# Other PSUM banks for two convolution units and the output sums, and two low halves on GpSimd

### What does this kernel compute?

```python
h = jnp.concatenate([meta, x], axis=1)
u = rms_norm(h, g_mix[i]) @ w_in[i]
c_b, c_c, c_x, p_in, q, k, v = jnp.split(u, SPLITS, axis=-1)
y_conv = c_b * causal_dwconv(c_c * c_x, w_conv[i])
y_pool = multiscale_pool(p_in, w_pool[i], pool_scale[i])
y_attn = stick_breaking_attention(to_heads(q), to_heads(k), to_heads(v))
y_attn = y_attn.transpose(0, 2, 1, 3).reshape(b, l, ATTN_WIDTH)
h = h + jnp.concatenate([y_conv, y_pool, y_attn], axis=-1) @ w_out[i]
m = rms_norm(h, g_mlp[i]) @ w_up[i]
h = h + jnp.square(jax.nn.relu(m)) @ w_down[i]
return rms_norm(h, g_final)[:, N_META:]
```

### What was edited?

Units cx1 and cb1 go to banks 3 and 4 in place of 1 and 0. They wait for the exponentials of the last pair's larger half, which read those banks, in place of the save two units earlier. The output product's half 0 sums in bank 1 (cb0's) and half 1 in bank 0 (cc1's), and each half waits for the save of its own bank's unit alone, no longer for all units. The weighing of the last pair's larger half comes one step later. UP_BANKS and LAST_BANKS swap 0 and 1. GpSimd makes the low half of the output chunks 3 and 5, in place of VectorE, in a loop at the end of its program, with a semaphore of its own.

```diff
--- before.py
+++ after.py
@@ -41,13 +41,14 @@
 
 Z_BANK = (6, 2)
 Y_BANK = 5
-OUT_BANKS = (0, 1)
-UP_BANKS = (0, 7, 2)
+OUT_BANKS = (1, 0)
+LATE_BANKS = {("cx", 1): 3, ("cb", 1): 4}
+UP_BANKS = (1, 7, 2)
 TURN_BANKS = (3, 4)
 H_BANKS = (3, 2, 4, 5)
 SUM_BANKS = (5, 6)
 LAST_CUTS = [(0, 512), (512, 256), (768, 256)]
-LAST_BANKS = (5, 6, 1)
+LAST_BANKS = (5, 6, 0)
 OUT_CUTS = [(0, 352), (352, 288), (640, 384)]
 
 
@@ -300,12 +301,15 @@
     TURN_AT = {PERIOD * p + 14: (p, 1) for p in range(PAIRS - 1)} | {PERIOD * p + 18: (p, 0) for p in range(PAIRS - 1)}
     TURN_AT |= {CONV_STEPS + 24: (PAIRS - 1, 1), CONV_STEPS + 32: (PAIRS - 1, 0)}
     WEIGH_AT = {PERIOD * p + 21: (p, 1) for p in range(PAIRS - 1)} | {PERIOD * p + 25: (p, 0) for p in range(PAIRS - 1)}
-    WEIGH_AT |= {CONV_STEPS + 37: (PAIRS - 1, 1), CONV_STEPS + 48: (PAIRS - 1, 0)}
+    WEIGH_AT |= {CONV_STEPS + 38: (PAIRS - 1, 1), CONV_STEPS + 48: (PAIRS - 1, 0)}
 
     def chunk_unit(u):
         kind, i = UNITS[u][:2]
         return {"pool": POOL_AT, "k": K_AT}[kind] + i if kind in ("pool", "k") else CONV_AT + u - UNIT_CONV
 
+    def unit_bank(u):
+        return LATE_BANKS.get(UNITS[u], u % 2)
+
     def own_width(u):
         return {("pool", 0): NEAR, ("pool", 1): HALO}.get(UNITS[u], OWN if UNITS[u][0] == "cb" else TAPPED)
 
@@ -327,6 +331,11 @@
 
     def split_rank(n):
         return SPLITS.index(n) + 1
+
+    POOL_SPLITS = (OUT_AT + 3, OUT_AT + 5)
+
+    def lo_rank(n):
+        return sum(i not in POOL_SPLITS for i in SPLITS[:SPLITS.index(n) + 1])
 
     def piece_rank(p, h, i):
         return 3 * p + (i + 1 if h else 3)
@@ -366,6 +375,7 @@
         raw_loaded = [sem(f"raw_loaded{i}") for i in range(len(raw))]
         wv_hi_done, wv_lo_done = sem("wv_hi_done"), sem("wv_lo_done")
         consts_made, mask_loaded, dve_step, pool_step = sem("consts_made"), sem("mask_loaded"), sem("dve_step"), sem("pool_step")
+        lo_pool = sem("lo_pool")
         hi_done, lo_done, out_used, mlp_used = sem("hi_done"), sem("lo_done"), sem("out_used"), sem("mlp_used")
         x_hi_done, x_lo_done, sq_made, sq_zero = sem("x_hi_done"), sem("x_lo_done"), sem("sq_made"), sem("sq_zero")
         own_made = sem("own_made")
@@ -390,6 +400,9 @@
             sem("gained"), sem("stored"))
         o_made = [sem("o_made0"), sem("o_made1"), sem("o_made2")]
 
+        def lo_of(n):
+            return (lo_pool, POOL_SPLITS.index(n) + 1) if n in POOL_SPLITS else (lo_done, lo_rank(n))
+
         def used(n):
             if n < POOL_AT:
                 return q_part, n - Q_AT + 1
@@ -415,7 +428,7 @@
                 elif before is not None and whole(before):
                     sp_eng.wait_ge(*used(before))
                 elif before is not None:
-                    sp_eng.wait_ge(lo_done, split_rank(before))
+                    sp_eng.wait_ge(*lo_of(before))
                 elif raw_slot(n) == 14:
                     sp_eng.wait_ge(v_ready, NB + 1)
                 elif raw_slot(n) >= IN_PLACE:
@@ -500,6 +513,11 @@
                     pool.dma_start(mask_bf[r:r + OWN, :], mask_src[:, c, :]).then_inc(mask_loaded, 16)
             pool.wait_ge(mask_loaded, 16 * 8)
             nc.gpsimd.memset(q_heads[:], 0.0).then_inc(consts_made, 1)
+
+            for n in POOL_SPLITS:
+                hi, lo = parts(n)
+                pool.wait_ge(hi_done, split_rank(n))
+                nc.gpsimd.tensor_tensor(lo, raw[raw_slot(n)][:], hi.bitcast(F32), ALU.subtract).then_inc(lo_pool, 1)
 
         @block.scalar
         def _(act):
@@ -693,6 +711,8 @@
                 dve.wait_ge(dve_step, steps[0])
 
             def split_lo(n):
+                if n in POOL_SPLITS:
+                    return
                 hi, lo = parts(n)
                 dve.wait_ge(hi_done, split_rank(n))
                 nc.vector.tensor_tensor(lo, raw[raw_slot(n)][:], hi.bitcast(F32), ALU.subtract).then_inc(lo_done, 1)
@@ -734,7 +754,7 @@
                 return r_row[:, N_META:LP].rearrange("p (b t) -> p b t", t=P)[:, :, P - n:P]
 
             def unit_psum(u, n):
-                return psum[:, u % 2, 0:NB * n].rearrange("p (b t) -> p b t", b=NB)
+                return psum[:, unit_bank(u), 0:NB * n].rearrange("p (b t) -> p b t", b=NB)
 
 
             split_lo(Q_AT)
@@ -967,7 +987,7 @@
         @block.tensor
         def _(pe):
             def wait_chunk(n):
-                pe.wait_ge(lo_done, split_rank(n))
+                pe.wait_ge(*lo_of(n))
 
             def value_step(b, bank, k):
                 c, m = keys(b), rows(b)
@@ -1054,14 +1074,16 @@
                         pe.wait_ge(own_made, 2)
                     else:
                         wait_chunk(n)
-                    if u >= 2:
+                    if UNITS[u] in LATE_BANKS:
+                        pe.wait_ge(a_made, 5 * (PAIRS - 1) + 3)
+                    elif u >= 2:
                         pe.wait_ge(proj_free, u - 1)
                     else:
                         pe.wait_ge(v_saved, u + 1)
                 if whole(n):
                     w = own_width(u)
                     x = x_own[k // (KT // 2)][:, k % (KT // 2), :].rearrange("p (b t) -> p b t", t=NEAR)[..., NEAR - w:]
-                    ins = nc.tensor.matmul(psum[:, u % 2, 0:NB * w], raw[raw_slot(n)][:, k * P:(k + 1) * P], x,
+                    ins = nc.tensor.matmul(psum[:, unit_bank(u), 0:NB * w], raw[raw_slot(n)][:, k * P:(k + 1) * P], x,
                                            start=(k == 0), stop=(k == KT - 1))
                     if k == KT - 1:
                         ins.then_inc(proj_ready, 1)
@@ -1130,7 +1152,7 @@
                 k = OUT_ORDER[i]
                 wait_chunk(OUT_AT + i)
                 if i == 0:
-                    pe.wait_ge(proj_free, len(UNITS))
+                    pe.wait_ge(proj_free, len(UNITS) - 3 + n)
                 if k < 4:
                     pe.wait_ge(mixed_split, 1)
                 else:
```

### What did one profiled run look like?

How to read it: one execution, slowest core, us unless ns; L and a number is a source line. 1 busy time by engine, 2 the same in 40 slices (tenths; PEclk the granted TensorE clock), 3 DMA queues, 4 the chain that set the end, 5 groups by cost and what they waited for, 6 DMA issues and landing times.

```text
span 280.6 us, 3916 instructions; the slowest of 8 cores (266.3 to 280.6 us)
## 1 busy us (share of the span) xinstructions
PE 270.0 (96%) x1500; PEld 229.1 (82%) x1500; DVE 185.2 (66%) x242; ACT 165.6 (59%) x238; POOL 10.1 (4%) x21
## 2 busy tenths in 40 slices
PE   8899999999999999999998899999999999999992
PEld 3688888689989989899897788888888888888881
DVE  5557712677349277384497998679685959595854
ACT  3456767865054383362574736599494949586732
POOL 7510000000000000000000000000000000000000
PEclk9999999999999999999999988888888888888887
DMA  6899999799919440040695998899999999970002
GB/s 165 240 302 308 327 285 277 246 238 276 308 39 225 114 137 15 2 150 0 161 275 158 267 321 221 230 287 297 310 326 333 335 310 335 307 252 0 2 0 75
DMA packets 17618, 59.32 MB, mean 211 GB/s; under 512 B 2480, under 2 KB 3120, under 8 KB 17600
## 3 DMA queue, kind: packets, MB, share of 16 engines
q1 hardware_dynamic: 17200, 58.74, 70.3%
q10 hardware_dynamic: 144, 0.20, 0.2%
q0 software_dynamic: 256, 0.13, 0.2%
HBM read 58.41 MB, written 0.52 MB: 210 GB/s over the span
## 4 chain that ended last, share of the span: by engine, by line
PE 89%; DVE 5%; DMA 2%; ACT 1%; issue 1%; SPq 0%; DVEq 0%; ACTq 0%
PE psum L1189 18%; PE psum L1079 18%; PE psum L1223 16%; PE psum L975 14%; PE psum L1142 4%; PE psum L1102 4%; PE psum L1125 3%; PE psum L1064 2%; PE psum L1023 2%; DMA x_raw<-xt 2%; PE psum L997 2%; PE psum L1200 1%; PE psum L1110 1%; PE psum L1007 1%; PE psum L1210 1%; DVE c_sum L847 1%
## 5 line engine op out<-in xcount | busy, mean ns | idle before, releaser
L698 DVE TENSOR_TENSOR rc_lo<-raw,rc_hi 128x1024 fp32r<-128x1024 f32 x49 | 57.2, 1220 | 4.7 <-ACT rc_hi L512 4.6
L1079 PE MATMUL psum<-xt_hl,rb_hi 128*128 128x352 f32 (+2 forms) x208 | 50.4, 326 | 0.3 <-DVE k_f L773 0.3
L512 ACT ACTIVATE rc_hi<-raw 128x1024 fp32r<-128x1024 f32 x49 | 48.3, 1047 | 0.5 <-PE psum L1142 0.4
L698 DVE TENSOR_TENSOR rb_lo<-raw,rb_hi 128x1024 fp32r<-128x1024 f32 x32 | 38.2, 1221 | 12.1 <-ACT rb_hi L512 11.8
L512 ACT ACTIVATE rb_hi<-raw 128x1024 fp32r<-128x1024 f32 x32 | 32.5, 1051 | 22.4 <-PE psum L1079 19.9
L1079 PEld LDWEIGHTS psum<-xt_hl,rb_hi 128*128 128x128 f32 x208 | 35.2, 188 | 0.8 <-issue 0.4
L975 PE MATMUL psum<-wv_hi,xt_hl 128*128 128x512 f32 x112 | 34.9, 391 | 0.0
L1079 PE MATMUL psum<-xt_hl,rb_lo 128*128 128x352 f32 (+2 forms) x104 | 33.0, 317 | 0.0
L975 PEld LDWEIGHTS psum<-wv_hi,xt_hl 128*128 128x128 f32 x112 | 21.0, 188 | 4.5
L975 PE MATMUL psum<-wv_lo,xt_hl 128*128 128x512 f32 x56 | 21.8, 389 | 0.0
L773 DVE TENSOR_TENSOR k_f<-psum,r_row 128x352 f32<-128x352 f32 (+1 forms) x12 | 6.2, 514 | 21.8 <-PE psum L1079 21.8
(11 more groups left out here) (179 smaller groups left out, 488.1 us busy)
## 6 DMA issues: line engine op xcount, KB each, us to landing
raw<-w_all SPq DMA_DIRECT2D x91, 512.0 KB, 8.5
row<-x_rows SPq DMA_DIRECT2D x9, 512.0 KB, 7.2
x_raw<-xt SPq DMA_DIRECT2D x6, 520.0 KB, 10.9
x_raw<-xt SPq DMA_DIRECT2D x2, 256.0 KB, 5.4
x_tok<-x_rows SPq DMA_DIRECT2D x1, 512.0 KB, 10.8
g_final_b<-g_final SPq DMA_DIRECT2D x1, 512.0 KB, 8.6
head<-head SPq DMA_DIRECT2D x1, 396.0 KB, 3.0
x_raw<-xt SPq DMA_DIRECT2D x1, 264.0 KB, 5.1
```

Source lines behind the costliest of these rows:

```text
L512: nc.scalar.activation(parts(n)[0], raw[raw_slot(n)][:], ACT.Copy).then_inc(hi_done, 1)
L698: nc.vector.tensor_tensor(lo, raw[raw_slot(n)][:], hi.bitcast(F32), ALU.subtract).then_inc(lo_done, 1)
L1079: ins = nc.tensor.matmul(dst, w, x, start=(k == 0 and i == 0), stop=(k == KT - 1 and i == len(passes) - 1))
```

### How long did it take before?

| what | value |
|---|---|
| time, median of 3 runs | 282.8 us |
| profiled execution: its time, its span | 282.38 us, 280.6 us |
| PE, PEld busy | 270.0 us (96%), 229.1 us (82%) |
| DVE, ACT, POOL busy | 185.2, 165.6, 10.1 us |
| L698 DVE rc_lo, mean of one, count | 1220 ns, 49 |
| L512 ACT rc_hi, mean of one, count | 1047 ns, 49 |
| span and clock of core 3, the slowest | 280.6 us, 0.919 |
| span and clock of core 5 | 267.6 us, 0.998 |

### What happened to the run time?

Faster: a run takes 4.9% less time than it did.

The changed kernel took 268.43, 269.17, 281.47 and 285.89 us in four executions (median 275.32 us), the kernel before 282.5 to 282.92 us in its four. The ratio that counts is 0.9512 (95% interval 0.9454 to 0.957), and it stands on the two executions at 268.43 and 269.17 us: in them all eight cores kept the full clock. In the other two, cores 4 and 5 had mean clocks of 0.89 and 0.93 and spans of 279.5 to 284.1 us, while the other six took 264.0 to 266.3 us. Two effects must be kept apart: what the change does at a given clock, and whether cores lose the clock.

What follows compares the result with a forecast made beforehand. It took PE (TensorE) to bound the stretch, busy 96% of the span, with no idle time behind to absorb gains: 1.0 + 0.9 + 0.4 - 0.4 = 1.9 us, so 282.8 - 1.9 = 280.9 us, range 279.6 to 282.9 us.

Steps and rivals of the forecast that it cites:

- three waits: TensorE's waits between last convolution units and first MLP transposes: 1.0 us before cx1, 0.9 before output product, 0.4 before h transposes.
- a cost for GpSimd: VectorE time lost if it and GpSimd slow each other during the scans releasing the last transposes; 0.4 us set against the gain.
- lose the clock 15 us sooner: Slowest core, 0.81 from 165 us: an earlier fall costs 2.9 us, giving 283.8 us; slower by over 0.2% had chance 0.12.
- The waits of 1.0 and 0.9 us: Before unit cx1 (bank 1 held by cb0) and the output product (cb1's save): both idle times go, 1.0 and 0.9 us.
- The third wait: Before the transposes of h, behind two VectorE subtractions: moving two chunks to GpSimd removes most of 0.4 us.

### Why was the prediction wrong?

The prediction was 280.9 us with a range of 279.6 to 282.9 us: faster by 1.9 us, as a sum of three waits less a cost for GpSimd. The direction was right. The measured ratio was 0.9512 and the executions behind it took 268.4 and 269.2 us, so the gain was some 14 us, and the range missed it. That the direction came out right is luck for all but 0.84 us of it: the forecast gave no reason for the rest. And the rest did not come each time: the changed kernel's other two executions, in which two cores lost the clock, took 281.5 and 285.9 us.

- **The main cause: no core lost TensorE's clock.** In the kernel before two of the eight cores went from full clock to 0.81 of it at 161 us and stayed there; they took 280.2 and 280.6 us, the other six 266.3 to 267.6. In the changed kernel's two short executions all cores kept the clock and the slowest took 266.6 and 267.4 us. About 13 us of the difference is that, and under 1 us is work saved. A repeat on another chip showed it again: the kernel before lost the clock in 26 of 44 pairs of cores (0 and 1, 2 and 3, and so on) and never ran under 281.8 us; the whole change lost it in 3 of 24 and took 267.7 to 268.7 us in three executions of six.
- **The step that failed.** I took the clock as given: the slowest core would run at 0.81 from 161 us on with either kernel, so I took the saved work off 282.8 us. The runs showed the clock of the slowest core to be the large term, 13 us of the 14, and not the same for the two kernels. What I did say of it, that TensorE without its pauses might lose the clock 15 us sooner and cost 2.9 us, had the wrong sign: cores that lost it fell later (161 us before; 163 to 172 us with the pauses gone) or not at all, except on a chip where most cores of both kernels fell at 143 to 146 us.
- **Why the change keeps the clock stays open.** It removed two pauses of TensorE (1.0 us before unit cx1, 0.9 us before the output product), and the pauses alone do not explain it. With the new banks alone they were gone too, and 25 of 36 pairs lost the clock, most at 170 to 171 us, behind a new pause of 1.5 us before the transposes of h. But with one of the two chunks on GpSimd besides, that pause was 2.1 us and only 4 of 24 pairs lost it, on another chip. One core of the whole change fell at 163 to 164 us though its TensorE had been busy without a pause for 15 us. With the pause before the output product put back in the whole change, 15 of 32 pairs lost it, 13 of them near 161 us, and the fastest of eight executions took 282.3 us; with GpSimd's two subtractions alone, pauses as before, 10 of 28 did, and two executions took 269.4 and 269.6 us. The kernel before lost it in 25 of 44 pairs on the chip of these two and of the banks alone. The whole change was not run on that chip, so what its parts do there can't be set against it. What the counts suggest, that the low share needs the banks and some work on GpSimd, is not shown.
- **The gain holds on some chips only.** Beside the two short executions of the first four, the low share of lost pairs was seen in one repeat. On another chip the kernel before lost the clock in 139 of 168 pairs and the whole change in 42 of 52, and the two took 282.9 and 282.6 us at best: a ratio of 0.9953 (0.9873 to 1.0032). In the profiles there most cores fell at 143 to 146 us, before the change acts. The Trainium skill ("TensorE: Matmul & The Clock Gate", section "Seeing it yourself") states a peak-current limit that takes a whole die to 13/16 of its clock when more than two of its cores do dense matmuls. The 0.81 agrees; the whole die does not: here pairs of cores fell, with the other pair of the same die at full clock (in the kernel before, cores 2 and 3 at 0.92 beside 0 and 1 at 0.995 and 0.998).
- **The waits of 1.0 and 0.9 us were rightly read.** The forecast had units cx1 and the output product start without them, and both vanished. With banks and waits alone the output product started 2.2 us sooner (20.04 us after the save of the last keys, 22.22 before).
- **The third wait was misread.** I took the 0.44 us before the transposes of h as something to remove, and added it to the two other waits. It was the sign that VectorE, not TensorE, decides when h is added: with the banks alone it grew to 1.5 us, and of the 2.2 us that TensorE gained 1.06 us reached the MLP. VectorE had one gap of 1.0 us before; with the banks alone that was closed and it ran without a pause to the addition of h, so it had nothing more to give. With the whole change the wait was 0.9 us, twice what I had counted as gone.
- **GpSimd's cost was mis-sized.** I set 0.4 us for it and thought 2.4 us of relief ample. VectorE's scan ahead of the last transposes took 2.11 us in place of 1.26, and a small tensor_scalar 0.96 in place of 0.28, each ending with or about its own length after GpSimd's subtraction: 1.5 us lost. The two subtractions moved save 2.4 us, but the first of them stood where VectorE had waited for TensorE anyway (with GpSimd's part alone that wait grew from 0.98 to 2.11 us). Alone, GpSimd's part made the first MLP product 0.14 us later; on top of the banks it cost 0.22 us (33.62 against 33.40 us from the save of the last keys to the first MLP product), and with only the second of the two chunks on GpSimd it cost 1.0 us (34.42 us). So the work saved by the whole change is 0.84 us, not 1.9. Cores at full clock agree: 265.4 us (median of 90) against 266.3 (138).
- **That VectorE and GpSimd stand still for each other** the traces show in both directions: VectorE's 1.22 us subtraction took 3.38 beside GpSimd, GpSimd's 2.36 us one took 3.03 beside VectorE, while VectorE's operations that read one operand from PSUM kept their time (0.30 us with GpSimd running, 0.30 without). The Trainium skill ("SBUF — State Buffer", section "SBUF: two separate sides") says that the two engines share a pair of ports by an exclusive lock, which a VectorE operation with two SBUF inputs or in a two-port mode takes for its whole length. The trace agrees.

### What carries over to other kernels?

When the slowest core is one that has lost TensorE's clock, the saved microseconds are the small term: look at the granted clock of every core, at the moment it falls, and at what TensorE did just before it, and compare kernels on cores at equal clock besides comparing their times. A change worth under 1 us of work can go with a gain of 14 us or with none: count how many core pairs lose the clock, over many executions and on more than one chip, before the gain is believed, and try each part of a change on the same chip as the whole. In this kernel work given to GpSimd was free for VectorE only where VectorE read an operand from PSUM or waited; beside a scan or a subtraction of two SBUF tensors one of the two engines stood still.

### What was not expected of the hardware?

- TensorE's clock fell to 0.81 at few moments, which go with the kernel's phase and the chip: 143 to 146 us on one chip, with all kernels; 161 us with the kernel before on others; 170 to 172 us with the banks alone; 11 to 12 us on single pairs. A fall at 144 us gives a core of the kernel before 281.4 us, one at 161 us 280.1 us, none 266.3 us; one at 171 us gives a core with the banks alone 278.5 us.
- A fall can be undone in the middle of the kernel: cores 6 and 7 of one execution of the kernel before ran at 0.81 from 12 us on and returned to full clock at 174 to 175 us. It was no pause that came before it: TensorE of core 6 was busy 1.00 of 1.00 us in that microsecond, with 22 small products where the two microseconds before had 9 and 10, and its 0.49 us of idle time came only behind, at 175.1 us.

```profile
173.00:174.00 1.00, 1.00 (x10) 1.00 (x8) 0.92 (x3) 0.00 (x0) 0.00 (x0) 0.81 1.24 258
174.00:175.00 1.00, 1.00 (x22) 0.78 (x21) 0.98 (x1) 0.00 (x0) 0.00 (x0) 0.89 0.87 238
```

- With a pause of 1.55 us ahead of it, the output product ran for about 3.5 us at 0.50 on four of six cores that otherwise kept the clock, and cost them 1.6 us.
- GpSimd's float32 subtraction of 128 x 1024 took 2.36 us with little beside it, VectorE's 1.22 us: 1.9 times.
